# Both LayerNorms of a decoder block shifted by the mean of half the tiles, with partial sums on VectorE

### What does this kernel compute?

```python
def _layernorm(x, g, b):
    mu = jnp.mean(x, axis=-1, keepdims=True)
    xc = x - mu
    var = jnp.mean(xc * xc, axis=-1, keepdims=True)
    return xc * lax.rsqrt(var + LN_EPS) * g + b
...
mixed = (sigmoid(gate_a) * y_gla + sigmoid(gate_b) * y_mla) @ w_out
h = _layernorm(DN_ALPHA * h + mixed, ln1_g, ln1_b)
u = h @ w_up
u = causal_depthwise_conv3(u, conv_w) + conv_b
u_gate, u_val = u[..., :D_FF], u[..., D_FF:]
f = (jax.nn.silu(u_gate) * u_val) @ w_down
h = _layernorm(DN_ALPHA * h + f, ln2_g, ln2_b)
```

### What does the change do?

The plan of each norm gets five steps. After tile 4 (`m`) the mean of tiles 0 to 3, reduced on VectorE and summed over partitions by one product, is subtracted from all tiles; the tiles still to come are scaled by ALPHA in the same instruction, and their residual becomes a plain add. ScalarE squares tiles 0 to 4 in one instruction and tiles 5, 6 and 7 one by one. Between tiles 6 and 7 (`p`) VectorE reduces tiles 4 to 6 and the seven squared tiles, and TensorE begins the two sums from these. After tile 7 one product each ends them (`s`, `v`); `e` forms the variance as the mean square less the squared deviation of the mean. Two one-column activations, Ln at the first `dna` step and Silu after the first norm, cause table loads at those places.

```diff
+SHIFT_TILES = 4
...
+def norm_steps(which, t):
+
+    if t == SHIFT_TILES:
+        plan(which + "m", 0, 1)
+    if t == KT - 2:
+        plan(which + "p", 0, 0)
+    if t == KT - 1:
+        plan(which + "s", 0, 1)
+        plan(which + "v", 0, 1)
+        plan(which + "e", 0, 0)
...
         plan("wo", t, 1, KT)
-        if t == 0:
-            plan("ln1s", 0, 1)
-    plan("ln1e", 0, 0)
-    plan("ln1v", 0, 1)
+        norm_steps("ln1", t)
...
     plan("dna", 0, 1, DN_FIRST)
-    plan("ln2s", 0, 1)
     plan("dna", 1, 1, DN_FIRST)
     for t in range(KT):
         plan("dn", t, t >= 2, FT if t >= 2 else FT - DN_FIRST)
-    plan("ln2e", 0, 0)
-    plan("ln2v", 0, 1)
+        norm_steps("ln2", t)
...
+                if banks and name not in ("ln1s", "ln1v", "ln2s", "ln2v"):
...
-                    if n:
-                        residual_sum(tile("ln1s"), n - 1, NQ, free(tile("wo", n - 1)))
-                elif name == "ln1e":
-                    residual_sum(tile("ln1s"), KT - 1, NQ, free(tile("wo", KT - 1)))
-                elif name == "ln2e":
-                    residual_sum(tile("ln2s"), KT - 1, OWN, (sm["res_ok"], KT))
+                elif name in ("ln1m", "ln2m"):
+                    ncols = NQ if name == "ln1m" else OWN
+                    pe.wait_ge(sm["ln_first_ok"], 1 if name == "ln1m" else 2)
+                    pe.matmul(ps(t)[:, 0:ncols], ones, ln_first[:, 0:ncols], start=True, stop=True).then_inc(sm["mm"], 1)
+                elif name in ("ln1p", "ln2p"):
+                    which, stage, ncols = (name[0:3], 1, NQ) if name == "ln1p" else (name[0:3], 2, OWN)
+                    claim(tile(which + "s"))
+                    pe.wait_ge(sm["ln_rest_ok"], stage)
+                    pe.matmul(ps(tile(which + "s"))[:, 0:ncols], ones, ln_rest[:, 0:ncols], start=True, stop=False)
+                    claim(tile(which + "v"))
+                    pe.wait_ge(sm["ln_sq_sum_ok"], stage)
+                    pe.matmul(ps(tile(which + "v"))[:, 0:ncols], ones, ln_sq_sum[:, 0:ncols], start=True, stop=False)
+                elif name in ("ln1s", "ln2s"):
+                    ncols = NQ if name == "ln1s" else OWN
+                    pe.wait_ge(*(free(tile("wo", KT - 1)) if name == "ln1s" else (sm["res_ok"], KT)))
+                    pe.matmul(ps(t)[:, 0:ncols], ones, own_x[:, KT - 1, 0:ncols], start=False, stop=True).then_inc(sm["mm"], 1)
                 elif name in ("ln1v", "ln2v"):
                     ncols = NQ if name == "ln1v" else OWN
-                    for k in range(KT):
-                        if k % 4 == 0:
-                            pe.wait_ge(sm["sq_ok"], (1 if name == "ln1v" else 3) + k // 4)
-                        mm = pe.matmul(ps(t)[:, 0:ncols], ones, ln_sq[:, k, 0:ncols], start=k == 0, stop=k == KT - 1)
-                    mm.then_inc(sm["mm"], 1)
+                    pe.wait_ge(sm["sq_ok"], 4 if name == "ln1v" else 8)
+                    pe.matmul(ps(t)[:, 0:ncols], ones, ln_sq[:, KT - 1, 0:ncols], start=False, stop=True).then_inc(sm["mm"], 1)
...
-                    if name == "dn" and n:
-                        residual_sum(tile("ln2s"), n - 1, OWN, (sm["res_ok"], n))
...
+                if name == "dna" and n == 0:
+
+                    A.activation(junk[:, 1:2], ones[:, 0:1], ACT.Ln)
...
+                elif name in ("ln1m", "ln2m"):
+                    ncols = NQ if name == "ln1m" else OWN
+                    ac.wait_ge(sm["ln_shift_ok"], 2 if name == "ln1m" else 4)
+                    A.activation(ln_sq[:, 0:SHIFT_TILES + 1, 0:ncols], own_x[:, 0:SHIFT_TILES + 1, 0:ncols], ACT.Square).then_inc(sm["sq_ok"], 1)
+                elif name == "wo":
+                    if n > SHIFT_TILES:
+                        ac.wait_ge(*free(t))
+                        A.activation(ln_sq[:, n, :], own_x[:, n, :], ACT.Square).then_inc(sm["sq_ok"], 1)
                 elif name in ("ln1e", "ln2e"):
-                    ncols = NQ if name == "ln1e" else OWN
-                    done = sm["xc_ok"], 0 if name == "ln1e" else 2
-                    for i in range(2):
-                        ks = slice(4 * i, 4 * i + 4)
-                        ac.wait_ge(done[0], done[1] + i + 1)
-                        A.activation(ln_sq[:, ks, 0:ncols], own_x[:, ks, 0:ncols], ACT.Square).then_inc(sm["sq_ok"], 1)
-                elif name in ("ln1v", "ln2v"):
-                    first = name == "ln1v"
+                    first = name == "ln1e"
                     ncols = NQ if first else OWN
-                    ac.wait_ge(*made(t))
-                    A.activation(ln_rs[:, 0:ncols], ps(t)[:, 0:ncols], ACT.Ln, bias=cst("eps_ln"), scale=1.0 / D).then_inc(sm["ev_a"], 1)
-                    ac.wait_ge(*free(t))
+                    ac.wait_ge(*free(tile("ln1v" if first else "ln2v")))
+                    own_chain.step(A.activation(ln_rs[:, 0:ncols], ln_rs[:, 0:ncols], ACT.Ln, bias=cst("eps_ln")))
                     A.activation(ln_rs[:, 0:ncols], ln_rs[:, 0:ncols], ACT.Exp, scale=-0.5).then_inc(sm["ln_rs_ok"], 1)
...
+                        A.activation(junk[:, 0:1], ones[:, 0:1], ACT.Silu)
...
                 elif name == "dn":
                     t = tile("dna", n) if n < 2 else t
                     if n >= 2:
-                        ac.wait_ge(*free(tile("dna" if n < 4 else "dn", n - 2)))
+                        ac.wait_ge(sm["res_ok"], n - 1)
                     second(t, y_part[n % 2][:, :], OWN)
+                    if n > SHIFT_TILES:
+                        ac.wait_ge(sm["res_ok"], n + 1)
+                        A.activation(ln_sq[:, n, 0:OWN], own_x[:, n, 0:OWN], ACT.Square).then_inc(sm["sq_ok"], 1)
...
+            def ln_sums(n, ncols):
+
+                def over(dst, src):
+                    return V.tensor_reduce(dst[:, 0:ncols], src[:, :, 0:ncols].rearrange("p k c -> p c k"), axis=AX, op=ALU.add)
+
+                stage = 1 if ncols == NQ else 2
+                if n < SHIFT_TILES:
+                    over(ln_first, own_x[:, 0:SHIFT_TILES, :]).then_inc(sm["ln_first_ok"], 1)
+                else:
+                    over(ln_rest, own_x[:, SHIFT_TILES:KT - 1, :]).then_inc(sm["ln_rest_ok"], 1)
+                    ve.wait_ge(sm["sq_ok"], 4 * stage - 1)
+                    over(ln_sq_sum, ln_sq[:, 0:KT - 1, :]).then_inc(sm["ln_sq_sum_ok"], 1)
...
                 elif name == "wo":
                     ve.wait_ge(*made(t))
-                    V.scalar_tensor_tensor(own_x[:, n, :], own_x[:, n, :], ALPHA, ps(t)[:, 0:NQ], ALU.mult, ALU.add).then_inc(sm["ev_v"], 1)
+                    if n > SHIFT_TILES:
+                        V.tensor_tensor(own_x[:, n, :], ps(t)[:, 0:NQ], own_x[:, n, :], ALU.add).then_inc(sm["ev_v"], 1)
+                    else:
+                        V.scalar_tensor_tensor(own_x[:, n, :], own_x[:, n, :], ALPHA, ps(t)[:, 0:NQ], ALU.mult, ALU.add).then_inc(sm["ev_v"], 1)
+                    if n in (SHIFT_TILES - 1, KT - 2):
+                        ve.wait_ge(*free(t))
+                        ln_sums(n, NQ)
                 elif name == "dn":
                     t = tile("dna", n) if n < 2 else t
                     y = y_part[n % 2][:, :]
                     add_halves(t, y, y, OWN)
                     ve.wait_ge(*free(t))
-                    V.scalar_tensor_tensor(own_x[:, n, 0:OWN], own_x[:, n, 0:OWN], ALPHA, y, ALU.mult, ALU.add).then_inc(sm["res_ok"], 1)
+                    if n > SHIFT_TILES:
+                        V.tensor_tensor(own_x[:, n, 0:OWN], own_x[:, n, 0:OWN], y, ALU.add).then_inc(sm["res_ok"], 1)
+                    else:
+                        V.scalar_tensor_tensor(own_x[:, n, 0:OWN], own_x[:, n, 0:OWN], ALPHA, y, ALU.mult, ALU.add).then_inc(sm["res_ok"], 1)
+                    if n in (SHIFT_TILES - 1, KT - 2):
+                        ve.wait_ge(sm["res_ok"], n + 1)
+                        ln_sums(n, OWN)
+                elif name in ("ln1m", "ln2m"):
+
+                    ncols = NQ if name == "ln1m" else OWN
+                    ve.wait_ge(*made(t))
+                    V.tensor_scalar(ln_mean[:, 0:ncols], ps(t)[:, 0:ncols], 1.0 / (SHIFT_TILES * P), None, ALU.mult).then_inc(sm["ev_v"], 1)
+                    ve.wait_ge(*free(t))
+                    done, rest = slice(0, SHIFT_TILES + 1), slice(SHIFT_TILES + 1, KT)
+                    mean = ln_mean[:, 0:ncols].unsqueeze(1)
+                    V.tensor_tensor(own_x[:, done, 0:ncols], own_x[:, done, 0:ncols], mean.broadcast_to([P, SHIFT_TILES + 1, ncols]),
+                                    ALU.subtract).then_inc(sm["ln_shift_ok"], 1)
+                    V.scalar_tensor_tensor(own_x[:, rest, 0:ncols], own_x[:, rest, 0:ncols], ALPHA,
+                                           mean.broadcast_to([P, KT - SHIFT_TILES - 1, ncols]), ALU.mult, ALU.subtract).then_inc(sm["ln_shift_ok"], 1)
+                    ve.wait_ge(sm["ln_shift_ok"], 2 if name == "ln1m" else 4)
                 elif name in ("ln1e", "ln2e"):
```

(44 more changed lines are left out.)

### What does the profiler show before the change?

How to read it: one execution, slowest core, us unless ns; L and a number is a source line. 1 busy time by engine, 2 the same in 40 slices (tenths; PEclk the granted TensorE clock), 3 DMA queues, 4 the chain that set the end, 5 groups by cost and what they waited for, 6 DMA issues and landing times.

```text
span 499.0 us, 10834 instructions; the slowest of 8 cores (491.2 to 499.0 us)
## 1 busy us (share of the span) xinstructions
PE 455.2 (91%) x3654; PEld 427.9 (86%) x3654; DVE 318.1 (64%) x563; ACT 257.8 (52%) x509; POOL 34.1 (7%) x50
## 2 busy tenths in 40 slices
PE   1999999979899999999999999999399999977982
PEld 1888588869899999998999999999399999966982
DVE  2358679768444665353688787232569999988832
ACT  3346799247244544365624533101468888876613
POOL 0000100000000000000000000000003333440000
PEclk9999999999899999999999999999889999995995
DMA  7981101292855566534220205599459999889301
GB/s 197 276 298 44 49 36 43 71 292 103 248 200 186 171 221 215 197 98 150 93 85 1 85 3 167 190 314 343 167 160 305 331 322 322 284 274 305 152 1 42
DMA packets 26004, 87.89 MB, mean 176 GB/s; under 512 B 2736, under 2 KB 4912, under 8 KB 25952
## 3 DMA queue, kind: packets, MB, share of 16 engines
q1 hardware_dynamic: 23856, 85.21, 52.3%
q10 hardware_dynamic: 2096, 2.00, 1.5%
HBM read 86.67 MB, written 0.52 MB: 175 GB/s over the span
## 4 chain that ended last, share of the span: by engine, by line
PE 70%; DVE 11%; DMA 7%; ACT 5%; issue 5%; DVEq 0%; SPq 0%; ACTq 0%
PE psum_all L741 13%; PE psum_all L643 12%; PE psum_all L645 12%; PE psum_all L644 12%; PE psum_all L738 11%; PE psum_all L745 5%; DMA raw<-w_own 3%; DMA raw_r<-w_own 3%; DVE s_max L1424 2%; DVE psum_all L1347 1%; ACT conv_v L1188 1%; PE psum_all L914 1%; DVE conv_g L1527 1%; DMA raw<-xT 1%; DVE mix_lo_own L1319 1%
## 5 line engine op out<-in xcount | busy, mean ns | idle before, releaser
L643 PE MATMUL psum_all<-x_hi,ws_hi 128*128 128x512 f32 x112 | 44.7, 399 | 10.5 <-DVE ws_lo L1226 10.5
L644 PE MATMUL psum_all<-x_hi,ws_lo 128*128 128x512 f32 x112 | 44.3, 395 | 0.0
L645 PE MATMUL psum_all<-x_lo,ws_hi 128*128 128x512 f32 x112 | 44.2, 395 | 0.0
L1209 POOL TENSOR_TENSOR f_sb<-conv_v,conv_g 128x128 f32<-128x128 f32 x22 | 18.3, 830 | 344.0 <-ACT conv_g L1179 342.8
L643 PE MATMUL psum_all<-att_hi,ws_hi 128*128 128x260 f32 x128 | 37.5, 293 | 2.2 <-DVE q_rope L1399 2.2
L644 PE MATMUL psum_all<-att_hi,ws_lo 128*128 128x260 f32 x128 | 36.9, 288 | 0.0
L645 PE MATMUL psum_all<-att_lo,ws_hi 128*128 128x260 f32 x128 | 36.8, 288 | 0.0
L643 PEld LDWEIGHTS psum_all<-x_hi,ws_hi 128*128 128x128 f32 x112 | 21.5, 192 | 16.0 <-issue 11.6
L738 PE MATMUL psum_all<-parts,mix_hi_own 128*128 128x260 f32 x219 | 34.5, 293 | 0.6 <-DVE mix_lo_own L1319 0.2
L1319 DVE TENSOR_TENSOR mix_lo_own<-raw,mix_hi_own 128x1024 bf16<-128x1024 f32 (+2 forms) x29 | 29.7, 1029 | 2.0 <-ACT mix_hi_own L950 1.3
L738 PEld LDWEIGHTS psum_all<-parts,mix_hi_own 128*128 128x128 f32 x219 | 28.5, 188 | 1.8 <-issue 1.7
(11 more groups left out here) (280 smaller groups left out, 1277.0 us busy)
## 6 DMA issues: line engine op xcount, KB each, us to landing
raw<-w_own SPq DMA_DIRECT2D x88, 512.0 KB, 5.2
raw_r<-w_own SPq DMA_DIRECT2D x46, 512.0 KB, 6.5
raw<-xT SPq DMA_DIRECT2D x8, 512.0 KB, 7.8
raw<-w_win SPq DMA_DIRECT2D x7, 512.0 KB, 5.4
raw<-x_tok SPq DMA_DIRECT2D x7, 512.0 KB, 3.6
raw_parts<-w_own SPq DMA_DIRECT2D x5, 512.0 KB, 4.4
own_x<-xT ACTq DMA_DIRECT2D x1, 520.0 KB, 16.0
pos_i<-pos ACTq DMA_DIRECT2D x1, 512.0 KB, 11.6
```

What stands on the lines that cost most here:

```text
L643: pe.matmul(ps_out, w_h, m_h, start=start, stop=False)
L644: pe.matmul(ps_out, w_l, m_h, start=False, stop=False)
L645: return pe.matmul(ps_out, w_h, m_l, start=False, stop=stop)
L1209: nc.gpsimd.tensor_tensor(f_sb[:, i, :], conv_v[i % 2][:, :], conv_g[i % 2][:, :], ALU.mult).then_inc(sm["f_ok"], 1)
```

### What were the times without the change?

| | |
|---|---|
| median of 3 runs | 500.49 us (499.56 to 500.61) |
| the profiled execution's own time | 500.64 us |
| its span, the slowest core | 499.0 us |
| spans of the 8 cores | 491.2 to 499.0 us |
| TensorE (PE) busy | 455.2 us, 91% |
| VectorE (DVE) busy | 318.1 us, 64% |
| ScalarE (ACT) busy | 257.8 us, 52% |
| DMA | 87.89 MB, mean 176 GB/s |

### What did the forecast say?

Once weight products run out, one chain of short VectorE, ScalarE and TensorE steps was taken to bound both norms. LN1 +2.6 and LN2 -2.7 us, together about nothing, plus 1.4 us of clock gave 501.8 us, range 497.0 to 506.0.

### Did it help?

The kernel now needs 0.6% more time.

The changed kernel took 503.51 us (median of 5 runs, 502.08 to 505.48) against 500.61 us (5 runs) on the same chip: a ratio of 1.006, with a 95% interval of 1.003 to 1.0089. It is slower, by about 3 us. Ratios here are taken from the fast executions alone, those in which no die of the chip shows a lower clock throughout, so that they can differ in the last digit from a quotient of two medians.

The account below looks back on a forecast made before the run.

Parts of the forecast that it names:

- Fewer steps behind the last residual add: From the last residual add to the first multiply by ln_rs: about 3.1 us left, gaining 2.4 us in LN1, 4.5 in LN2.
- The wait between tiles 6 and 7: TensorE waits for residual 6 and two reduces: LN1's last residual about 5 us later, LN2's tile 7 about 4 us late.
- The residual sums taken out: Ahead of the last tile six 0.44 us sums go, one mean product comes: 2.2 us gained in LN2, hidden in LN1.
- The clock at tile 7: After TensorE runs dry, tile 7 may run partly at half speed in both norms: +1.4 us in all.

### Why was the prediction right in direction and too low by 1.7 us?

The forecast was 501.8 us and slower; 503.51 us was measured, against 500.61 before. The cause it named is the one that the runs show: TensorE takes its instructions in order, and the two products of the partial sums stand between the weight products of tiles 6 and 7, so that TensorE waits for a residual, a square and two reduces before it may begin tile 7, the last one. On the slowest core 6.3 us lie between tiles 6 and 7 in the first norm and 6.5 in the second. With these two products put behind tile 7 and all else of the change kept, the kernel takes 0.9837 times the time of before instead of 1.006.

The size came out partly by luck, as errors of the forecast cancelled. Step by step, in medians over the 8 cores unless one core is named; the stage of the residuals is the time from the first to the last residual add of a norm's tiles:

- **Fewer steps behind the last residual add.** Forecast: 2.4 us in the first norm and 4.5 in the second. Measured from add to multiply: 6.65 to 3.5 us and 9.15 to 4.1 us, so 3.15 and 5.05. On the core that the forecast read, 5.8 and 8.5 us stood before, which gives 2.3 and 4.4; in the first norm the clock had fallen on five of the other cores while the 16 variance products ran (2.69 to 3.61 us instead of 2.03), in the second they took 2.68 to 3.62 us (2.80 on the core that was read), and that went, too. 1.35 us of the second norm's gain is the table load, shown by placing the loads alone. The Trainium skill, page "ScalarE: Activation LUTs", section "What ACT_TABLE_LOAD costs", has about 1283 ns for the load and about 1380 ns for a drain; the trace agrees with the first (1283 ns), and only about as much left the tail: ScalarE had stood idle for 2.60 us ahead of the load, and no drain shows on this chain.
- **The wait between tiles 6 and 7.** Forecast: the reduces take 0.7 and 1.65 us, and the last residual of the first norm ends 5.0 us late without the clock, tile 7 of the second starts about 4 us late. The reduces took 0.60 and 1.84. The residuals of the first norm took 7.2 us longer (13.9 to 21.1). 3.3 us of that stayed with the two products moved behind tile 7 (17.2), where the timeline has squares, weight splits and reduces waiting for each other on ScalarE and VectorE. 2.0 us are the clock, as 19.1 us were left when TensorE was kept busy in its waits, and the 1.9 between are the wait: most of the 6.3 us pass while the last residual would have to wait for the reduces and a weight split anyway. So 5.2 us without the clock, near the 5.0 of the forecast. In the second norm tile 7 started 6.5 us after tile 6 had ended, where about 4 were forecast: ScalarE's square of tile 5 waited for a residual that stood behind weight splits on VectorE, and held up the copy out of PSUM of tile 6, so that residual 6 ended 3.5 us after its product (477.66 to 481.13) and not 1.15. The end of the second norm in the timeline of the changed kernel:

```profile
477.38 0.28 PE L756 MATMUL psum_all<-f_b,mix_lo_latent 128*128 128x128 bf16 x2
477.97 1.22 DVE L1335 TENSOR_TENSOR mix_lo_branches<-raw,mix_hi_branches 128x1024 bf16<-128x1024 f32 x1
...
479.49 0.29 DVE L1515 TENSOR_TENSOR own_x<-own_x,y_part 128x128 f32<-128x128 f32 x1
479.88 0.31 ACT L1189 ACTIVATE ln_sq<-own_x 128x128 f32<-128x128 f32 x1 [2.30 <-DVE own_x L1515]
480.10 0.25 ACT L1044 COPY y_part<-psum_all 128x128 f32<-128x128 f32 x1
...
480.84 0.29 DVE L1515 TENSOR_TENSOR own_x<-own_x,y_part 128x128 f32<-128x128 f32 x1
...
482.04 0.77 PE L915 MATMUL psum_all<-ln_rest,consts_sb 128*128 128x128 f32 x2 [4.37 <-DVE ln_rest L1341]
```

Without the clock the wait cost this stage 5.2 us (31.0 with TensorE kept busy, 25.8 with the products behind tile 7) and not 6.5, as the last residual then still waits for VectorE's reduces.

- **The residual sums taken out.** Forecast: 2.2 us in the second norm, from six sums of 0.44 us less one. With the two products behind tile 7 the stage was 3.2 us shorter than before (29.0 to 25.8), but this is not the price of the sums. Among other products a sum takes 0.22 us of TensorE (residuals of the first norm came every 2.01 us with it and every 1.79 without). The first old sum had a wait of its own: VectorE was busy with weight splits, and TensorE stood 1.8 to 2.7 us, depending on the core, until the first residual was there. The wait of TensorE on one core of the kernel before (in total, times, longest), and the window in which its clock was down there:

```profile
PE psum_all L754 <- DVE own_x L1479: 2.3, 1, 2.3
```

```profile
451.30:461.50 10.20, 7.93 (x45) 7.39 (x44) 7.87 (x10) 5.34 (x8) 0.00 (x0) 0.50 0.92 288
```

Of this low clock 6.5 us lie behind the first residual, at 455.0 us. In the kernel before, seven of the eight cores had a mean granted clock of 0.89 to 0.94 in the stage of the residuals and took 28.7 to 30.1 us for it; the eighth had 1.00 and took 27.3. With the products behind tile 7 the clock was 0.99 to 1.00 on all eight, and all took 25.8 to 25.9 us. So about 1.7 of the 3.2 us are clock that the change gives back, a term that the forecast did not have. That the wait for the first residual kept the clock down is not shown, as no run took out that wait alone. Without the clock at tile 7 the stage came out 2.0 us longer (29.0 to 31.0), where 4.0 - 2.2 = 1.8 had been forecast: here a wait taken too short and a gain taken too small cancelled, by luck.

- **The clock at tile 7.** This is the term that was mis-sized most: forecast at 1.4 us in all, measured at 3.75. In the first norm tile 7 ran wholly at a granted clock of 0.50 (3.68 us against 1.97), in the second at a mean of 0.60 (6.71 against 4.24), on the slowest core. With 18 products whose results are dropped in each wait, and stretches about as long, the clock stayed at 1.00 and the stages got 2.0 and 1.75 us shorter in the median. The forecast had read the fall to 0.69 in the old tail of the second norm as what follows when TensorE runs dry, and then counted it for a part of each tile 7 only. The Trainium skill, page "TensorE: Matmul & The Clock Gate", section "HAM oscillation — how this bites in real kernels", describes a burst of matmuls that starts at the lower level after each wait; the trace agrees at both tiles 7, at 0.50 and 0.60.

Together, by stages: the residuals of the first norm +7.2 us, its tail -3.15, the up products -0.15, the residuals of the second norm +3.75, its tail -5.05, which is 2.6 us (2.7 as the median of the cores' sums) and 2.9 by the medians of the runs, where 1.3 had been forecast. The clock at tile 7 was forecast 2.35 us too low. What the change gave back was forecast too low as well: 1.3 us in the two tails, which were read on a core where the clock had mostly held, and about 1.7 us of clock at the start of the down products, which made up for the longer wait there.

### What carries over to other kernels?

A partial sum taken early saves nothing where its consumer holds up other work: on an engine with one order of instructions put the product that waits behind the independent work, not ahead of it. Here this order alone was worth 2.2% of the time. Count a wait of several us on TensorE twice, once for its length and once for the clock of what follows; filling it with products whose result is dropped tells the two apart, and here it also kept the clock where the wait stayed. Look for a low clock in the kernel before, too, on all cores: a change that removes work can give clock back, and a chain read on one core doesn't show how much. Price a product that runs among others by the spacing of its neighbours with and without it, not by its own duration.

### What was not expected of the hardware?

A product whose result is thrown away can pay: with 18 of them in each wait between tiles 6 and 7 the granted clock stayed at 1.00 through the waits and tile 7, and the kernel took 0.9953 of the time of before, against 1.006 with the same waits left empty.

VectorE's reduces over tiles of 130 columns did not go by elements: three tiles took 0.60 us (390 elements, 1.5 ns each), four 1.05 us (520, 2.0 ns) and seven 1.84 us (910, 2.0 ns). Why three tiles are cheaper was not tried.
